# All rests of the second token half on GpSimd, in three residual products whose output is split for the next product

## The chip, the cores and the metric

One Trainium2 chip, one of its cores. The metric is the device time of one execution in microseconds; three runs of the kernel before gave a median of 4195.84 us (4190.08 to 4208.63). Engines are named as the profile names them: PE is TensorE's matmuls (PEld its weight loads), DVE is VectorE, ACT is ScalarE, POOL is GpSimd, SP is the queue that issues most DMAs. PEq, POOLq and the like are an engine's sequencer.

## What is computed

Two transformer blocks over 1024 tokens of 1024 channels, fp32. The first has an mLSTM and window-attention mixer and a convolutional GLU, the second four mixing branches with gates and a SiLU GLU. Cut to what matters here, the places where a product is added to the residual and the sum is normalised:

```python
x = x + g_a * (jnp.concatenate([y_m, y_a], axis=-1) @ w_out[l])            # "mix"
x = x + g_f * conv_glu(modulate(rmsnorm(x, norm_ffn[l]), sh_f, sc_f), ...)  # its product with w_down is "down1"
x = rmsnorm(x, final_norm)                                                  # then rmsnorm_2(x, attn_norm_g_2)
...
x = x + merged @ w_out_2[l]                                                 # "out2"
hn = rmsnorm_2(x, ffn_norm_g[l])
gu = hn @ w_up[l]
h = jax.nn.silu(gu[..., :FFN_HIDDEN]) * gu[..., FFN_HIDDEN:]
x = x + h @ w_down[l]                                                       # "down2"
return rmsnorm_2(x, final_norm_g)
```

`modulate(h, shift, scale)` is `h * (1 + scale) + shift`.

## The kernel before, in words

Channels lie on the 128 partitions (8 tiles of 128, `DK` = 8), tokens along the free dimension, in two halves of 512 (`BANK`). The kernel is a row of stages. Each is a block with its own instruction list for each engine; a block ends when all five engines have reached its end, and `end_stage` behind it clears semaphores and is a barrier of all engines.

fp32 products are made of three passes over rounded pairs. A value v is kept as hi (v rounded to the product's format, fp32r) and lo, the rest v - hi rounded in the same way; a product is hi·hi + hi·lo + lo·hi. "Rounding" is the step that makes hi, "rest" the step that makes lo.

`product_norm` is one stage: residual product, residual addition, RMS norm. It runs four times, under the names mix, down1, out2 and down2. It takes the product for the first token half, then for the second; on each half the product is summed in PSUM by PE, added to x by DVE (`take`), squared by ACT (`square`), summed over the channels by PE with a matrix of ones, and turned into a factor r by ACT (`inverse`). Then, tile by tile k = 0 to 7:

- `scale` on DVE (L1583) writes plain = x * gain * r;
- `rounding` on ACT (L1508, or L1510 where a shift is added on the way) writes hi and counts the semaphore `rounded`;
- `rest` (DVE, L1589, or L1591 with the shift; on POOL L1640) writes lo, into the same memory as plain, and needs hi of its tile;
- in down1 alone (`outer` is given, two norms follow one another) `outer_scale` on DVE (L1596) also scales x.

For the first half these steps run beside the matmuls of the second half. For the second half they run behind the last matmul of the stage, and the next stage can't begin before the block ends. The order on DVE is written out in `tiles`, the order on POOL in the block's `gpsimd` list: POOL adds the squares of half 0 (L1635, 7 additions), and in down1 it then makes the rests of tiles 1, 3, 5, 7 of half 1 (L1640).

What differs between the calls: mix has a shift and no outer; down1 has outer and no shift; out2 has neither; down2 makes no pair (`h` is None), so it has no rounding and no rest. mix, down1 and out2 save x to HBM on SP (L1462), a half at a time, and the block waits for that save too.

Behind mix and out2 stand the feed-forward stages. There POOL splits the weights (L200 rounds, L201 makes the rest) and PE's first matmul (L172) waits for it. Behind down1 stands the stage of the second block that begins with SP's loads from L2712 and a weight split at L2210 and L2212.

Of the kernel before, what the change touches and what calls it, by code (L numbers as in the profile page):

```python
# [7 lines left out]
F32 = mybir.dt.float32  # L8
F32R = mybir.dt.float32r
ALU = mybir.AluOpType  # L10
# [5 lines left out]
DK = D // P  # L16
# [1410 lines left out]
def product_norm(c, name, w, k_tiles, src, x, gate, first, bufs, h, gain, shift=None, outer=None, save=None, other=None):  # L1427

    nc = c.nc  # L1430
# [4 lines left out]
    part = lambda half: slice(half * BANK, (half + 1) * BANK)  # L1435
# [4 lines left out]
    first_loaded, saved, hi_made, lo_made, used, summed, taken, squared, added, mean_ready, mean_read, r_ready, scaled, rounded, rest_made, outer_made, squares_weighed, gains_made = (  # L1440
        c.sem(f"{name}_{n}") for n in ("first", "saved", "hi", "lo", "used", "summed", "taken", "squared", "added", "mean", "mean_read",
                                       "r", "scaled", "rounded", "rest", "outer", "weighed", "gains"))
# [9 lines left out]
    with nc.Block() as block:  # L1452
        @block.sync
        def _(sp):
            sp.dma_start(first[0][:, :, :], first[1]).then_inc(first_loaded, 16)
            for u in range(2 * K):
                if u >= 2:
                    sp.wait_ge(lo_made, u - 1)
                sp.dma_start(raw[:, u % 2, :], w[:, u % K, :]).then_inc(loaded[u % 2], 16)
            for half in saves:  # L1460
                x_ready(sp, half)
                sp.dma_start(save[1][:, :, part(half)], save[0][:, :, part(half)]).then_inc(saved, 16)  # L1462
            if saves:
                sp.wait_ge(saved, 32)
# [66 lines left out]
        def _(dve):  # L1531
            step = c.dve.on(dve)
# [47 lines left out]
            def scale(half, k):  # L1580
                r = r1(half) if outer is None else r12(half)
                dst = h[2][:, k, part(half)] if h is not None else x[:, k, part(half)]
                nc.vector.scalar_tensor_tensor(dst, x[:, k, part(half)], g(k), r, ALU.mult, ALU.mult).then_inc(scaled, 1)  # L1583

            def rest(half, k):
                dve.wait_ge(rounded, DK * half + k + 1)
                hi, plain, lo = h[0][:, k, part(half)].bitcast(F32), h[2][:, k, part(half)], h[1][:, k, part(half)]
                if shift is None:
                    ins = nc.vector.tensor_tensor(lo, plain, hi, ALU.subtract)  # L1589
                else:  # L1590
                    ins = nc.vector.scalar_tensor_tensor(lo, plain, shift(k), hi, ALU.add, ALU.subtract)  # L1591
                ins.then_inc(rest_made, 1)

            def outer_scale(half, k):
                dve.wait_ge(scaled, DK * half + k + 1)
                nc.vector.scalar_tensor_tensor(x[:, k, part(half)], x[:, k, part(half)], outer[0][:, k:k + 1], r1(half),  # L1596
                                               ALU.mult, ALU.mult).then_inc(outer_made, 1)

            def tiles(half):
                for k in range(DK + 1):  # L1600
                    if k < DK:
                        scale(half, k)
                    if k and h is not None and (half == 0 or k % 2 or outer is None):
                        rest(half, k - 1)
                    if k and outer is not None:
                        outer_scale(half, k - 1)
                    yield
# [4 lines left out]
            if outer is not None:  # L1612
                inverse(0)
            split_lo(K + R - 1)
            work = tiles(0)
            for u in range(K + R, 2 * K):
                split_lo(u)
# [8 lines left out]
            for _ in tiles(1):  # L1626
                pass

        @block.gpsimd
        def _(pool):  # L1630
            step = c.pool.on(pool)
            pool.wait_ge(squared, 1)
            for k in range(1, DK):
                pool.wait_ge(squared, k + 1)
                step(nc.gpsimd.tensor_tensor(total(0), sq(0, 0) if k == 1 else total(0), sq(0, k), ALU.add))  # L1635
            pool.nop().then_inc(added, 1)
            if h is not None and outer is not None:
                for k in range(1, DK, 2):
                    pool.wait_ge(rounded, DK + k + 1)
                    nc.gpsimd.tensor_tensor(h[1][:, k, part(1)], h[2][:, k, part(1)], h[0][:, k, part(1)].bitcast(F32), ALU.subtract).then_inc(rest_made, 1)  # L1640

        @block.tensor
        def _(pe):
# [2072 lines left out]
```

## Time and profile before

| | us |
|---|---|
| median of 3 runs | 4195.84 |
| lowest, highest | 4190.08, 4208.63 |
| the profiled execution's own time | 4197.49 |
| its span, first to last instruction | 4195.6 |
| PE busy | 3685.7 (88%) |
| DVE busy | 1439.9 (34%) |
| ACT busy | 1052.0 (25%) |
| POOL busy | 854.6 (20%) |
| mean granted TensorE clock | 0.933 |

Busy shares are averages over stages. What the change is worth has to be read at the ends of three stages, near 1023, 1824 and 3404 us of the span, where PE is idle and DVE, ACT and POOL finish the second token half. The kernel's time is the span and 1.9 us around it.

### The profile page before, as it was taken

What the parts mean: (1) busy time and instruction counts of PE and PEld (TensorE: products, weight loads), DVE (VectorE), ACT (ScalarE), POOL (GpSimd) and SP (SyncE); (2) the same over time, 40 slices, a digit from 0 to 9 for tenths busy, and PEclk for the clock granted to TensorE, in tenths of its full rate; (3) what the DMA queues carried; (4) which work ended last, traced back from release to release, by engine and by line L of the source; (5) the groups of instructions that cost most, each with busy time, mean ns of one, the idle gap of its engine ahead of it and who ended that gap; (6) DMA issues with size and microseconds to landing.
All of it is one profiled execution on the core that took longest, in us unless ns stands there. A gap on an engine that the chain in (4) does not pass through costs nothing. (4 is left out here: it accounts for less than half of the span.)

```text
span 4195.6 us, 46232 instructions
## 1 busy us (share of the span) xinstructions
PE 3685.7 (88%) x17523; PEld 2954.8 (70%) x17523; DVE 1439.9 (34%) x2084; ACT 1052.0 (25%) x1875; POOL 854.6 (20%) x680
## 2 busy tenths in 40 slices
PE   4689979977999979966999895789999779999898
PEld 3467768765888867844888674477777668888676
DVE  5244553454322334432324442134443330000343
ACT  3423421133111122310222351033333320000232
POOL 3110033111333300022222453001111113333000
PEclk7798989988999989988999997799999889999999
DMA  7610021122111122312111114222222321111322
GB/s 231 204 29 21 9 59 28 42 101 90 50 40 50 50 97 83 101 53 47 43 50 60 29 31 106 54 87 91 90 92 93 118 91 50 50 50 30 130 91 80
DMA packets 288681, 304.39 MB, mean 73 GB/s; under 512 B 28858, under 2 KB 234842, under 8 KB 287238
## 3 DMA queue, kind: packets, MB, share of 16 engines
q1 hardware_dynamic: 285880, 292.34, 22.4%
q10 hardware_dynamic: 2270, 9.25, 1.0%
q8 instruction: 95, 1.56, 0.2%
q0 software_dynamic: 384, 0.81, 0.1%
q14 instruction: 52, 0.43, 0.0%
HBM read 261.03 MB, written 40.67 MB: 72 GB/s over the span
## 5 line engine op out<-in xcount | busy, mean ns | idle before, releaser
L172 PE MATMUL ps<-h_hi_at,w_hi 128*128 128x512 f32 x1408 | 549.7, 390 | 46.2 <-POOLq L202 46.2
L172 PE MATMUL ps<-h_lo_at,w_hi 128*128 128x512 f32 x1408 | 549.3, 390 | 0.0
L172 PE MATMUL ps<-h_hi_at,w_lo 128*128 128x512 f32 x1408 | 549.0, 390 | 0.0
L172 PEld LDWEIGHTS ps<-h_hi_at,w_hi 128*128 128x128 f32 x1408 | 265.2, 188 | 102.8 <-POOLq L202 47.8
L2247 PE MATMUL ps<-xn_hi_at,w_hi 128*128 128x512 f32 x608 | 250.5, 412 | 87.8 <-POOL w_lo L2212 49.3
L172 PEld LDWEIGHTS ps<-h_lo_at,w_hi 128*128 128x128 f32 x1408 | 265.3, 188 | 55.3
L172 PEld LDWEIGHTS ps<-h_hi_at,w_lo 128*128 128x128 f32 x1408 | 265.2, 188 | 55.3
L2247 PE MATMUL ps<-xn_hi_at,w_lo 128*128 128x512 f32 x608 | 247.8, 408 | 0.0
L2247 PE MATMUL ps<-xn_lo_at,w_hi 128*128 128x512 f32 x608 | 247.2, 406 | 0.0
L200 POOL CAST w_hi<-xT 128x1024 fp32r<-128x1024 f32 x88 | 91.5, 1040 | 752.9 <-POOLq L63 752.9
L1653 PE MATMUL ps<-down_s_hi,down_w_hi 128*128 128x512 f32 x704 | 183.6, 399 | 49.4 <-ACT down_s_hi L1477 42.5
L736 PE MATMUL ps<-h_hi,stream_hi 128*128 128x512 f32 (+1 forms) x488 | 188.3, 386 | 37.4 <-POOL stream_lo L713 17.1
L201 POOL TENSOR_TENSOR w_lo<-xT,w_hi 128x1024 fp32r<-128x1024 f32 x88 | 211.6, 2404 | 7.0
L2247 PEld LDWEIGHTS ps<-xn_hi_at,w_hi 128*128 128x128 f32 x608 | 117.5, 193 | 122.5 <-POOL w_lo L2212 52.9
L3559 DVE TENSOR_TENSOR mg_w_lo<-mg_raw,mg_w_hi 128x512 fp32r<-128x512 f32 x184 | 140.5, 768 | 182.4 <-ACT mg_w_hi L3519 182.0
L3519 ACT CAST mg_w_hi<-mg_raw 128x512 fp32r<-128x512 f32 x184 | 115.0, 625 | 335.8 <-PE ps L3603 204.1
L1541 DVE TENSOR_TENSOR down_w_lo<-down_raw,down_w_hi 128x1024 fp32r<-128x1024 f32 x88 | 107.8, 1225 | 266.2 <-ACT down_s_hi L1477 265.9
L1653 PEld LDWEIGHTS ps<-down_s_hi,down_w_hi 128*128 128x128 f32 x704 | 134.3, 191 | 83.2 <-ACT down_s_hi L1477 43.3
L2107 DVE TENSOR_TENSOR hid<-ps,xT 128x1024 f32 x22 | 27.0, 1225 | 467.6 <-ACTq L2103 467.6
L736 PE MATMUL ps<-h_lo,stream_hi 128*128 128x512 f32 (+1 forms) x488 | 187.4, 384 | 0.0
L736 PE MATMUL ps<-h_hi,stream_lo 128*128 128x512 f32 (+1 forms) x488 | 186.7, 382 | 0.0
L3581 POOL TENSOR_TENSOR xT<-xT,sig 128x512 f32 x48 | 70.2, 1494 | 563.5 <-DVE sig L3550 563.5
(518 smaller groups left out, 6744.2 us busy)
## 6 DMA issues: line engine op xcount, KB each, us to landing
xT<-in_w_up SPq DMA_DIRECT2D x88, 512.0 KB, 5.0
down_raw<-in_w_down SPq DMA_DIRECT2D x88, 512.0 KB, 3.2
mg_raw<-in_w_gate SPq DMA_DIRECT2D x128, 256.0 KB, 2.6
wa<-in_w_ada SPq DMA_DIRECT2D x24, 1024.0 KB, 7.9
raw<-in_w_in SPq DMA_DIRECT2D x76, 256.0 KB, 2.9
mg_raw<-in_w_branch SPq DMA_DIRECT2D x56, 256.0 KB, 2.5
xT<-x_saved SPq DMA_DIRECT2D x3, 4096.0 KB, 12.6
stream_raw<-in_w_in SPq DMA_DIRECT2D x44, 256.0 KB, 2.8
```

The costliest lines, as they stand in the source:

```text
L172: last = nc.tensor.matmul(bank_of(s, part, n)[:, 0:size], w[:, k, :], r[:, k, at:at + size], start=(k == 0 and j == 0), stop=(k == k_tiles ...
L200: c.pool(nc.gpsimd.tensor_copy(hi, w))
L201: c.pool(nc.gpsimd.tensor_tensor(lo, w, hi.bitcast(F32), ALU.subtract))
L736: ins = nc.tensor.matmul(ps[:, self.bank + q % 2, 0:size], w[:, i % 2, k * P:(k + 1) * P], r[:, k, at:at + size], start=(x == 0), stop=(x ...
L1541: nc.vector.tensor_tensor(w_lo[:, u % R, :], raw[:, u % 2, :], w_hi[:, u % R, :].bitcast(F32), ALU.subtract)
L1653: ins = nc.tensor.matmul(c.ps[:, m, :], a[:, u % R, m * P:(m + 1) * P], b[:, u % R, :], start=(k == 0 and j == 0), stop=(k == K - 1 and j ...
L2107: c.dve(nc.vector.tensor_tensor(hid[:, bass.ds(tile, 1), :].rearrange("p o t -> p (o t)"), c.ps[:, 4 * s + 2:4 * s + 4, :].rearrange("p b ...
L2247: ins = nc.tensor.matmul(ps[:, half, :], w[:, n % 2, k * P:(k + 1) * P], x[:, 4 * kh + k, half * BANK:(half + 1) * BANK], start=(kh == 0 a ...
L3519: nc.scalar.copy(w_hi[:, s, :], w_raw[:, s, :]).then_inc(hi_ready[s], 1)
L3559: nc.vector.tensor_tensor(w_lo[:, s, :], w_raw[:, s, :], w_hi[:, s, :].bitcast(F32), ALU.subtract).then_inc(lo_ready[s], 1)
L3581: nc.gpsimd.tensor_tensor(dst, dst, sig[:, m, :], ALU.add).then_inc(added, 1)
```

## The change

The rests of the second half leave DVE in mix, down1 and out2, and POOL makes all eight of each. Where there is a shift (mix), DVE did shift and subtraction in one instruction; POOL first adds the shift to plain in place, waits for that step, and then subtracts.

```diff
@@ DVE, tiles(half)
                     if k < DK:
                         scale(half, k)
-                    if k and h is not None and (half == 0 or k % 2 or outer is None):
+                    if k and h is not None and half == 0:
                         rest(half, k - 1)
                     if k and outer is not None:
                         outer_scale(half, k - 1)
@@ POOL
             pool.nop().then_inc(added, 1)
-            if h is not None and outer is not None:
-                for k in range(1, DK, 2):
-                    pool.wait_ge(rounded, DK + k + 1)
-                    nc.gpsimd.tensor_tensor(h[1][:, k, part(1)], h[2][:, k, part(1)], h[0][:, k, part(1)].bitcast(F32), ALU.subtract).then_inc(rest_made, 1)
+            for k in range(DK if h is not None else 0):
+                pool.wait_ge(rounded, DK + k + 1)
+                plain = h[2][:, k, part(1)]
+                if shift is not None:
+                    step(nc.gpsimd.tensor_scalar(plain, plain, shift(k), None, ALU.add))
+                nc.gpsimd.tensor_tensor(h[1][:, k, part(1)], plain, h[0][:, k, part(1)].bitcast(F32), ALU.subtract).then_inc(rest_made, 1)
```

`step` lets POOL wait until the instruction's result is complete. The program's order on POOL in mix, from the sum of the squares (L1635) to the block's end (L1452); h_plain_at, h_hi_at and h_lo_at are plain, hi and lo. Before:

```order
L103 ISA
L1629 UNCONDITIONAL_BRANCH
L1635 TENSOR_TENSOR h_late<-h_late 128x512 x7
L1452 UNCONDITIONAL_BRANCH
L103 ISA
```

And of the change (the pair of L1641 and L1642 stands there eight times):

```order
L1635 TENSOR_TENSOR h_late<-h_late 128x512 x7
L1641 ISA
L1641 TENSOR_SCALAR h_plain_at<-h_plain_at,ada 128x512
L1642 TENSOR_TENSOR h_lo_at<-h_plain_at,h_hi_at 128x512
L1641 TENSOR_SCALAR h_plain_at<-h_plain_at,ada 128x512
L1642 TENSOR_TENSOR h_lo_at<-h_plain_at,h_hi_at 128x512
```

POOL gains 16 instructions and one more of kind ISA, which the compiler put ahead of the first TENSOR_SCALAR: it loads POOL's code library, waits for no semaphore and stands ahead of the wait for `rounded`.

The order on DVE in the second half of out2, from the residual addition (L1551). Before:

```order
L1551 TENSOR_TENSOR hid<-ps,hid 128x512 x8
L1583 SCALAR_TENSOR_TENSOR h_plain_at<-hid,vec,xT 128x512 x2
L1589 TENSOR_TENSOR h_lo_at<-h_plain_at,h_hi_at 128x512
L1583 SCALAR_TENSOR_TENSOR h_plain_at<-hid,vec,xT 128x512
L1589 TENSOR_TENSOR h_lo_at<-h_plain_at,h_hi_at 128x512
L1583 SCALAR_TENSOR_TENSOR h_plain_at<-hid,vec,xT 128x512
```

And of the change:

```order
L1589 TENSOR_TENSOR h_lo_at<-h_plain_at,h_hi_at 128x512 x2
L1551 TENSOR_TENSOR hid<-ps,hid 128x512 x8
L1583 SCALAR_TENSOR_TENSOR h_plain_at<-hid,vec,xT 128x512 x8
L1452 UNCONDITIONAL_BRANCH
L215 UNCONDITIONAL_BRANCH
```

DVE's eight scales now stand back to back, and its block ends behind them (the first row is the end of half 0's rests, which stay). In mix it is the same with L1591; in down1 only L1589's four go, and L1596 stays between the scales.

## Rows read from the trace of the kernel before

**Rows 1.** The page: busy time, share of the span, instructions, of three engines
```profile
PE 3685.7 (88%) x17523; PEld 2954.8 (70%) x17523; DVE 1439.9 (34%) x2084; ACT 1052.0 (25%) x1875; POOL 854.6 (20%) x680
```
**Rows 2.** Timeline, end of mix: start us, us, engine, line, op, tiles, count, [idle before]
```profile
1011.94 1.42 DVE L1583 SCALAR_TENSOR_TENSOR h_plain_at<-xT,gainx,h_late 128x512 f32<-128x512 f32 x2 [4.79 <-ACT h_late L1497]
1012.72 1.39 ACT L1510 ACTIVATE h_hi_at<-h_plain_at,ada 128x512 fp32r<-128x512 f32 x2 [0.82 <-DVE h_plain_at L1583]
1013.48 0.75 DVE L1591 SCALAR_TENSOR_TENSOR h_lo_at<-h_plain_at,ada,h_hi_at 128x512 fp32r<-128x512 f32 x1
1014.15 0.74 DVE L1583 SCALAR_TENSOR_TENSOR h_plain_at<-xT,gainx,h_late 128x512 f32<-128x512 f32 x1
...
1021.44 1.62 DVE L1591 SCALAR_TENSOR_TENSOR h_lo_at<-h_plain_at,ada,h_hi_at 128x512 fp32r<-128x512 f32 x2
...
1024.20 38.42 SPq L150 DMA_DIRECT2D xT<-in_w_up  x8
1030.26 1.04 POOL L200 CAST w_hi<-xT 128x1024 fp32r<-128x1024 f32 x1 [65.01 <-POOLq L63]
...
1033.82 0.80 PE L172 MATMUL ps<-h_hi_at,w_hi 128*128 128x512 f32 x1 [23.30 <-POOLq L202]
```
**Rows 3.** Busy time by stretch, end of mix; last columns PEclk, DMA share, GB/s
```profile
1012.00:1016.00 4.00, 0.00 (x0) 0.00 (x0) 3.87 (x6) 2.11 (x3) 0.00 (x0) 0.70 0.48 178
1016.00:1020.00 4.00, 0.00 (x0) 0.00 (x0) 4.00 (x7) 2.17 (x3) 0.00 (x0) 0.50 0.00 0
```
**Rows 4.** Timeline, end of down1
```profile
1814.79 0.74 DVE L1596 SCALAR_TENSOR_TENSOR xT<-xT,vec,hid 128x512 f32<-128x512 f32 x1
1815.00 1.66 POOL L1640 TENSOR_TENSOR xn_lo_at<-xn_plain_at,xn_hi_at 128x512 fp32r<-128x512 f32 x1 [2.60 <-ACT xn_hi_at L1508]
1815.46 1.75 DVE L1583 SCALAR_TENSOR_TENSOR xn_plain_at<-xT,vec,hid 128x512 f32<-128x512 f32 x1
...
1818.45 0.68 DVE L1589 TENSOR_TENSOR xn_lo_at<-xn_plain_at,xn_hi_at 128x512 fp32r<-128x512 f32 x1
...
1819.05 0.74 DVE L1596 SCALAR_TENSOR_TENSOR xT<-xT,vec,hid 128x512 f32<-128x512 f32 x1
...
1823.31 2.41 DVE L1596 SCALAR_TENSOR_TENSOR xT<-xT,vec,hid 128x512 f32<-128x512 f32 x2
...
1825.75 0.51 SPq L1462 DMA_DIRECT2D x_saved<-xT  x1
1833.82 0.35 SPq L2712 DMA_DIRECT2D xT<-in_rel_bias  x1
```
**Rows 5.** Timeline, end of out2
```profile
3393.92 1.41 DVE L1583 SCALAR_TENSOR_TENSOR h_plain_at<-hid,vec,xT 128x512 f32<-128x512 f32 x2 [5.21 <-ACT xT L1497]
3394.70 1.28 ACT L1508 CAST h_hi_at<-h_plain_at 128x512 fp32r<-128x512 f32 x2 [0.82 <-DVE h_plain_at L1583]
...
3402.95 1.46 DVE L1589 TENSOR_TENSOR h_lo_at<-h_plain_at,h_hi_at 128x512 fp32r<-128x512 f32 x2
...
3405.53 39.00 SPq L150 DMA_DIRECT2D xT<-in_w_up  x8
```
**Rows 6.** POOL's groups by form: busy us, mean ns, idle before
```profile
L2936 POOL TENSOR_TENSOR sb_s_lo<-sb_t,sb_s_hi 128x512 fp32r<-128x512 f32 x24 | 30.8, 1282 | 1.9
L2934 POOL CAST sb_s_hi<-sb_t 128x512 fp32r<-128x512 f32 x24 | 14.7, 613 | 43.8 <-DVE sb_t L2956 43.7
```
**Rows 7.** Timeline: POOL's chain of seven dependent additions in out2
```profile
3337.13 9.48 POOL L1635 TENSOR_TENSOR xT<-xT 128x512 f32<-128x512 f32 x7 [64.38 <-ACT xT L1483]
```
**Rows 8.** Lines L1635 and L3114 on POOL: ns min/median/max, first and last start
```profile
L1635 POOL TENSOR_TENSOR h_late<-h_late x7: 1282/1288/1297, 955.8 to 964.0; 128x512 f32<-128x512 f32 x7
...
L3114 POOLq MODIFY_POOL_CONFIG  x2: 70/72/74, 9.0 to 9.1; - x2
...
L3114 POOL TENSOR_TENSOR s_bpre<-s_bb,s_pre x1: 3686/3686/3686, 41.5 to 41.5; 128x2048 f32<-128x2048 f32 x1
L3114 POOL TENSOR_TENSOR xT<-s_bb,s_pim x1: 3697/3697/3697, 45.3 to 45.3; 128x2048 f32<-128x2048 f32 x1
```

## The prediction

> **What bounds the kernel now.** I read the page first, then the timeline at the ends of the three stages, then POOL's rows for the prices. PE is busy for 88% of the span [rows 1]: most of the kernel is matmul, and nothing in those stretches is touched, since the first halves keep their order. The changed work lies where PE has nothing left. At the end of mix [rows 2] DVE is the engine without a gap: a scale (L1583) and a rest (L1591) take turns from 1011.94 to 21.44 + 1.62, that is 1023.06. ACT's rounding (L1510) runs beside them and waits for DVE, POOL has no work. 1.14 us behind DVE's end SP issues the next stage's first load (1024.20), and POOL's split and PE's first matmul follow at 1030.26 and 1033.82. So what ends last in the block moves everything behind it one for one. The save of x is no cover: the DMA share is 0.48 up to 1016 and 0.00 from then on [rows 3], so it has landed. The clock gives no second effect: the granted clock is already 0.50, the lower level of 1.2 GHz, at 1016 to 1020 with PE idle, so a longer wait starts the next matmuls from the same level [rows 3].
>
> In down1 [rows 4] DVE is the last of the three again (23.31 + 2.41 gives 1825.72), but the last thing it does is outer_scale, then come the save, issued at 1825.75, and the next stage at 1833.82: 8.1 us in which POOL may finish for nothing. In out2 [rows 5] DVE ends with the rests at 02.95 + 1.46, that is 3404.41, and the next stage's load follows at 3405.53.
>
> **Price of a DVE instruction.** A rest begins at 1013.48 and the next scale at 1014.15, so one instruction moves DVE on by 0.67 us (its row reads 0.75, as neighbours overlap a little) [rows 2]. In down1 a rest moves DVE on by 0.60 us (1818.45 to 1819.05) [rows 4].
>
> **Price of a POOL instruction.** A subtraction of 128x512 takes 1.28 us, a rounding 0.61 us [rows 6]; a chain of seven where each waits for the last starts every (9.48 - 1.29)/6 = 1.37 us, so the wait of `step` costs 0.08 us [rows 7]. No row shows a tensor_scalar on POOL. Its lower end is the rounding (one input, no arithmetic, 0.61 us), its upper end I set at twice the subtraction, 2.56 us, since no row excludes it. It is nearest to the subtraction: it also computes in fp32, and it fetches a scalar from SBUF beside its tensor. I take 1.28 us.
>
> **POOL and DVE at once.** At 1815.00 POOL's rest begins while DVE's L1596 still runs; it takes 1.66 us, not 1.28, and DVE's next scale, begun at 1815.46, takes 1.75 us, not 0.74 [rows 4]. Each waits for the other: a rest on POOL costs DVE 1.01 us, and a scale costs a ready POOL up to its 0.67 us. I let the added tensor_scalar take turns with the scales as a subtraction does. The rule that bears on it: the Trainium skill (SBUF — State Buffer, "Who interferes with whom") lets a VectorE instruction with two SBUF inputs contend with any GpSimd instruction that reads SBUF, so a tensor_scalar would be shut out, and shut out in turn, as well. By that rule the sum stands; if only POOL's two-input instructions took turns, mix would be some 1.5 us less. No row of before shows it.
>
> **mix.** DVE: eight scales back to back from 1011.94, eight rests (8 x 0.67 = 5.4 us) gone. POOL: 16 instructions. The first rounding is there at about 1013.45 (half of L1510's pair from 1012.72) [rows 2]. POOL waits 0.5 us for the scale under way; then eight tiles of (1.28 + 0.08) + 1.28 = 2.64, 21.1 us; and five scales (k = 3 to 7) that slip in between its instructions, 0.6 us each, 3.0 us. Sum: 1013.45 + 0.5 + 21.1 + 3.0 = 1038.05, against 1023.06: **+15.0 us**. With a tensor_scalar of 0.61 us it is 8 x 0.67 = 5.4 less, +9.6; with 2.56 us 10.2 more, +25.2.
>
> The library load, a new instruction on POOL, I cost at nothing: it stands behind the last sum of squares of mix, which ends at 964.0 + 1.3 [rows 8], and the first tensor_scalar is due at 1013.45, so 48 us hide it. At the program's start it ran at 9.0 us and the first subtraction behind it at 41.5 us took 3.69 us, the second 3.70 [rows 8]: it needed at most 32.4 us and left nothing in the first call.
>
> **out2.** DVE: eight rests gone. POOL: eight subtractions, none with a step. First rounding at about 3394.70 + 0.68 = 3395.38 [rows 5]; 0.5 us wait, 8 x 1.28 = 10.2 us, five scales of 0.66, 3.3 us: 3409.4 against 3404.41, **+5.0 us**. If POOL always wins the turn: 3406.1, +1.7, the lower end; the upper end is one more scale's turn or two at most, 6.
>
> **down1.** DVE loses four rests (4 x 0.60 = 2.4 us) and is held by four more of POOL's (4 x 1.01 = 4.0 us): **+1.6 us** on the last outer_scale, and so on the save. Lower end 0.6, if the last of POOL's falls behind it, upper end 3. POOL's own last rest has the 8.1 us of the save as cover. Were that cover gone, it would cost one instruction more, 1.3 us. Who else waits: SP's save for `outer_made` alone; nothing is queued behind POOL's new waits but the block's end, and down2 makes no rests.
>
> **Sum.** 15.0 + 5.0 + 1.6 = 21.6 us on the profiled execution's own 4197.49: **4219 us**. That execution is 1.65 us above the median shown, so against the median 4195.84 the forecast is +0.5%: just at the edge of what a measurement of this kernel can tell from no change (0.5%, 21 us).
>
> **Rivals.**
> - **The tensor_scalar is cheap.** A one-input instruction that costs like the rounding, 0.61 us: +9.6 + 5.0 + 1.6 = 16.2 us, 4214 us, within 0.5%: not slower by what can be told. For it speaks that the two rows of equal shape differ by their inputs (0.61 and 1.28) [rows 6]; against it, that a rounding has no arithmetic. It decides from below 1.2 us, where the sum falls under 21 us. 
> - **The library load is not hidden**, or takes hold at the first call: between 0 and 32.4 us more, most of it covered. For it speaks only that 32 us at the start hid the only other load. The Trainium skill (GPSIMD Engine Reference, "Instruction dispatch") puts a first call behind a load at about 6 us more; that would be 4225 us.
> - **No change**, 4197 us: if something else than the block's end set the next stage. [Rows 2, 5] speak against it, the loads start 1.1 us behind DVE's end twice.
> - **Faster**: POOL would have to finish a tile of mix in less than (1023.06 - 1013.45)/8 = 1.20 us; its subtraction alone takes 1.28.
>
> **How the numbers follow.** Tensor_scalar near a subtraction: 0.42, and as its sum lies on the edge, 0.22 of it slower and 0.20 within. Dear: 0.30, slower. Cheap: 0.20, within. Load not hidden: 0.03, slower. No change: 0.03. Faster by over 0.5%: 0.02. So slower 0.22 + 0.30 + 0.03 = 0.55, within 0.5% 0.20 + 0.20 + 0.03 = 0.43, faster 0.02. Range: lower ends 9.6 + 1.7 + 0.6 = 11.9 give 4209, and as a new median may lie lower than the profiled execution, as here by 1.65 us, and the runs themselves spread by more, 4206; upper ends 25.2 + 6 + 3 = 34.2 give 4232. I take 4206 to 4232.
>
> **What would show it.** In the profile after: DVE's last scale in mix ends before POOL, POOL's last L1642 near 1038, the next stage's first load 1.1 us behind it; a mean of L1641's tensor_scalar near 1.3 us; DVE's scales of 1.75 us between POOL's in all three stages; POOL last in out2 at 5 us behind the old end; down1's save 1.6 us later. The forecast is wrong if a tensor_scalar's row reads near 0.6 or over 2, if scales aren't held up, if the ISA's load shows up as POOL idle behind 1013.5, or if anything outside the three ends moves by more than 2 us.

## The result

The changed kernel takes 4217.27 us (median of 18 runs, 4204.72 to 4226.61) against 4196.85 us for the kernel before in the same runs (18 runs, 4187.17 to 4209.77): a ratio of 1.0045, 95% interval 1.0034 to 1.0055. The medians lie 20.4 us apart, the ratio makes it some 19 us; either is just inside the 0.5% (21 us) that the prediction called the edge of what can be told. The forecast was 4219 us, in a range of 4206 to 4232. The profiled execution has a span of 4216.0 us, 20.4 us more than before.

The page of the profile shows little of it. PE, DVE and ACT are as busy as before, POOL has 44 us more (before: [rows 1]):

```profile
PE 3688.5 (87%) x17523; PEld 2956.8 (70%) x17523; DVE 1436.9 (34%) x2064; ACT 1051.5 (25%) x1875; POOL 898.8 (21%) x708
```

The end of mix, timeline of the changed kernel, to be set beside [rows 2] (start us, us, engine, line, op, tiles, count):

```profile
1012.22 7.19 DVE L1583 SCALAR_TENSOR_TENSOR h_plain_at<-xT,gainx,h_late 128x512 f32<-128x512 f32 x8 [4.79 <-ACT h_late L1497]
1013.01 2.71 ACT L1510 ACTIVATE h_hi_at<-h_plain_at,ada 128x512 fp32r<-128x512 f32 x4 [0.82 <-DVE h_plain_at L1583]
1013.83 2.49 POOL L1641 TENSOR_SCALAR h_plain_at<-h_plain_at,ada 128x512 f32<-128x512 f32 x1 [48.30 <-ACT h_hi_at L1510]
1016.40 1.36 POOL L1642 TENSOR_TENSOR h_lo_at<-h_plain_at,h_hi_at 128x512 fp32r<-128x512 f32 x1
1017.75 2.00 POOL L1641 TENSOR_SCALAR h_plain_at<-h_plain_at,ada 128x512 f32<-128x512 f32 x1
1019.83 1.26 POOL L1642 TENSOR_TENSOR h_lo_at<-h_plain_at,h_hi_at 128x512 fp32r<-128x512 f32 x1
1021.06 1.56 POOL L1641 TENSOR_SCALAR h_plain_at<-h_plain_at,ada 128x512 f32<-128x512 f32 x1
1022.71 1.26 POOL L1642 TENSOR_TENSOR h_lo_at<-h_plain_at,h_hi_at 128x512 fp32r<-128x512 f32 x1
1023.95 1.56 POOL L1641 TENSOR_SCALAR h_plain_at<-h_plain_at,ada 128x512 f32<-128x512 f32 x1
...
1037.14 1.26 POOL L1642 TENSOR_TENSOR h_lo_at<-h_plain_at,h_hi_at 128x512 fp32r<-128x512 f32 x1
...
1039.58 14.60 SPq L150 DMA_DIRECT2D xT<-in_w_up  x6
```

DVE is done at 1019.41. POOL is then at its second tile, goes on alone at 2.89 us a tile (1021.06 to 1023.95), and ends at 1038.40; the next stage's first load follows 1.18 us behind. Three of the eight scales are held up, the others take 0.74 or 0.75 us. The first and the third of these run beside POOL's tensor_scalars, the second beside a subtraction:

```profile
1014.88 1.10 DVE L1583 SCALAR_TENSOR_TENSOR h_plain_at<-xT,gainx,h_late 128x512 f32<-128x512 f32 x1
1016.56 1.75 DVE L1583 SCALAR_TENSOR_TENSOR h_plain_at<-xT,gainx,h_late 128x512 f32<-128x512 f32 x1
1018.24 1.17 DVE L1583 SCALAR_TENSOR_TENSOR h_plain_at<-xT,gainx,h_late 128x512 f32<-128x512 f32 x1
```

The ends of down1 and out2, the same view, to be set beside [rows 4] and [rows 5]:

```profile
1825.61 1.41 DVE L1583 SCALAR_TENSOR_TENSOR xn_plain_at<-xT,vec,hid 128x512 f32<-128x512 f32 x2
...
1827.09 5.06 POOL L1642 TENSOR_TENSOR xn_lo_at<-xn_plain_at,xn_hi_at 128x512 fp32r<-128x512 f32 x3 [135.55 <-ACT xn_hi_at L1508]
1827.61 1.75 DVE L1583 SCALAR_TENSOR_TENSOR xn_plain_at<-xT,vec,hid 128x512 f32<-128x512 f32 x1
...
1829.28 1.75 DVE L1596 SCALAR_TENSOR_TENSOR xT<-xT,vec,hid 128x512 f32<-128x512 f32 x1
...
1841.95 1.40 DVE L1596 SCALAR_TENSOR_TENSOR xT<-xT,vec,hid 128x512 f32<-128x512 f32 x2
...
1842.76 1.72 POOL L1642 TENSOR_TENSOR xn_lo_at<-xn_plain_at,xn_hi_at 128x512 fp32r<-128x512 f32 x1 [1.28 <-ACT xn_hi_at L1508]
1843.38 0.51 SPq L1462 DMA_DIRECT2D x_saved<-xT  x1
1851.44 0.35 SPq L2714 DMA_DIRECT2D xT<-in_rel_bias  x1
...
3411.31 10.45 DVE L1583 SCALAR_TENSOR_TENSOR h_plain_at<-hid,vec,xT 128x512 f32<-128x512 f32 x8 [5.21 <-ACT xT L1497]
...
3412.79 12.53 POOL L1642 TENSOR_TENSOR h_lo_at<-h_plain_at,h_hi_at 128x512 fp32r<-128x512 f32 x8 [48.69 <-ACT h_hi_at L1508]
...
3426.49 14.57 SPq L150 DMA_DIRECT2D xT<-in_w_up  x6
```

In out2 the eight scales take 10.45 us, not 8 x 0.67 = 5.4: five of them are held up by 1.01 us each. In down1 the last rest on POOL (1842.76) begins behind the last outer scales' start (1841.95 for the last two) and ends under the save.

A measure for all that follows is the **end of a stage**: from the first scale of the second half to the next stage's first load. Kernels that leave a stage alone repeat it within 0.03 us, while whole executions spread by some 20 us.

| kernel | mix | down1 | out2 |
|---|---|---|---|
| before | 12.26 | 25.34 | 11.61 |
| changed | 27.36 | 25.83 | 15.18 |
| difference | +15.10 | +0.49 | +3.57 |

The three differences make 19.2 us, which fits the measured ratio (0.0045 x 4197 = 18.9).

### The profile page after: what moved, and what is told of

Its sections match the earlier page's. It is cut to its first block and busy times, and to the rows that moved or that the text cites. A ratio compares the mean times of both kernels' runs of the same rounds, so it can differ in the third digit from the quotient of the medians.

```text
span 4216.0 us, 46242 instructions
## 1 busy us (share of the span) xinstructions
PE 3688.5 (87%) x17523; PEld 2956.8 (70%) x17523; DVE 1436.9 (34%) x2064; ACT 1051.5 (25%) x1875; POOL 898.8 (21%) x708
```

## The experiments

**mix alone.** The rests of the second half go to POOL in mix only.

```diff
-if k and h is not None and half == 0:
+if k and h is not None and (half == 0 or (shift is None and (k % 2 or outer is None))):
...
-for k in range(DK if h is not None else 0):
+for k in (range(DK) if shift is not None else range(1, DK, 2) if h is not None and outer is not None else ()):
```

> Only mix hands its eight rests to GpSimd; down1 and out2 stay as before. I read each stage from its second half's first scale to the next stage's first load (before: mix 12.3, down1 25.3, out2 11.6 us; changed kernel: 27.4, 25.8, 15.2). Theory (the three stage ends add up and nothing else moves): mix 27.4, down1 25.3, out2 11.6, and the whole +15 us on before, a ratio of 1.0036. Rival (a good part of the loss lies outside the ends, or the stages act on each other): the ends read the same but the ratio is nearer to 1.0045, or below 1.002.

Measured: mix 27.37, down1 25.31, out2 11.61. The ends add up as the theory has it. The whole gave a ratio of 1.0045, interval 1.0032 to 1.0059, which holds the theory's 1.0036 and the rival's 1.0045 alike, so the whole time doesn't tell them apart. The ends read as the theory has them and don't act on each other; what the whole has beyond the 15 us lies within its interval.

**No shift add.** POOL's tensor_scalar in mix is left out, so lo lacks the shift there.

```diff
-                if shift is not None:
-                    step(nc.gpsimd.tensor_scalar(plain, plain, shift(k), None, ALU.add))
```

> The changed kernel without GpSimd's tensor_scalar in mix: the shift is left out of the rest there, so lo lacks it, and the library load goes as well. Theory (mix costs what two GpSimd instructions per tile cost, 1.56 + 0.08 us of which is the tensor_scalar): mix behaves like out2, 15.2 to 15.6 us from first scale to next load, not 27.4; down1 25.8 and out2 15.2 unchanged. Rival (mix is long because GpSimd and VectorE shut each other out, whatever the instruction): mix stays over 20 us.

Measured: mix 15.19, down1 25.83, out2 15.17. mix is now out2's twin. The tensor_scalar and what hangs on it cost 12.2 of the 15.1 us; turns between POOL and DVE are not what makes mix long.

**Shift by a tensor_tensor.**

```diff
-step(nc.gpsimd.tensor_scalar(plain, plain, shift(k), None, ALU.add))
+step(nc.gpsimd.tensor_tensor(plain, plain, shift(k).to_broadcast([P, BANK]), ALU.add))
```

> The changed kernel with the shift added by a GpSimd tensor_tensor that reads the shift column broadcast along the tokens, in place of the tensor_scalar. Theory (the tensor_scalar is the dearer instruction, 1.56 against 1.28 us): mix falls by 8 x 0.28 = 2.2 us, less up to 0.7 us for more turns with VectorE, to some 25.2 to 25.9 us. Rival (two inputs always cost more than one on GpSimd, the broadcast one too): mix is 27.4 or more.

Measured: mix 23.75, a gain of 3.6 us and more than the theory's 1.5 to 2.2. Line L1641 in its profile (ns min/median/max):

```profile
L1641 POOL TENSOR_TENSOR h_plain_at<-h_plain_at,ada x8: 1034/1038/1484, 1000.5 to 1019.1; 128x512 f32<-128x512 f32 x8
```

An addition whose second input is one column, read again and again, takes 1.04 us, not the 1.26 us of two full tensors: 8 x (1.56 - 1.04) = 4.2 us, less 0.6 us. That fits more turns with DVE, whose eight scales took 9.76 us there and 7.19 us in the changed kernel. Of the ways to add the column that were tried here, the tensor_scalar on POOL is the dearest.

**Library load exposed.** One more wait and a semaphore instruction stand ahead of the load, so that it can't run before the first rounding.

```diff
+if shift is not None:
+    pool.wait_ge(rounded, DK + 1)
+    pool.nop().then_inc(added, 1)
 for k in range(DK if h is not None else 0):
```

> The changed kernel with one more wait on GpSimd, for the first rounding of the second half, ahead of the library load in mix, so that the load can no longer run in the 48 us before. Theory (the load is a real cost that is hidden in the changed kernel): mix grows by the load's own time, more than 2 us and at most 32 us; by the figure of the Trainium skill (GPSIMD Engine Reference, Instruction dispatch) it would be an estimated 6 us. Rival (nothing is loaded, since the library is resident): mix stays at 27.4 us.

Measured: mix 27.36, the same. The lines of L1644, which is L1641 in the changed kernel:

```profile
L1644 POOL TENSOR_SCALAR h_plain_at<-h_plain_at,ada x8: 1562/1563/2302, 1017.1 to 1038.6; 128x512 f32<-128x512 f32 x8
L1644 POOLq MODIFY_POOL_CONFIG  x2: 7/9/11, 1017.0 to 1017.0; - x2
```

The two instructions ran at 1017.0, on the path, in 7 and 11 ns, where the program's first pair took 70 and 74 ns [rows 8]; in the changed kernel, at 965.7, the pair takes 7 and 11 ns too. The first tensor_scalar behind it took 2.30 us, against 2.49 in the changed kernel, so no cost shows up in the first call either. My theory falls: there was nothing to hide. That the library was resident already fits this, but no run here switched libraries, so it is not shown. The 6 us that the Trainium skill gives (GPSIMD Engine Reference, "Instruction dispatch") is for a freshly loaded kernel; no run here shows one on the path.

**GpSimd behind the roundings.** In all three stages POOL's rests wait for all eight roundings.

```diff
-                pool.wait_ge(rounded, DK + k + 1)
+                pool.wait_ge(rounded, 2 * DK)
                 plain = h[2][:, k, part(1)]
```

> The changed kernel, but GpSimd begins its eight rests of each stage only when all eight roundings are there. Theory (turns cost VectorE 1.01 us each, and GpSimd's chain is the longer one): out2's scales take 5.4 us, not 10.5, GpSimd starts 6.1 us behind the first scale and needs 8 x 1.24 = 9.9 us, so out2 reads 17.2 us against 15.2. In mix 6.1 + 8 x 2.88 + 1.2 = 30.4 us against 27.4. In down1 VectorE's sixteen take 10.6 us, the save is issued at once and GpSimd's rests end 10.7 + 9.9 us behind the first scale (they start behind the last rounding, near 10.4): 21.5 us against 25.8. Rival (VectorE's long scales come from something else than GpSimd's turns): the scales read 1.75 us still and down1 does not fall.

Measured: mix 30.55, down1 21.17, out2 17.08, each within 0.4 us. DVE's scales take 0.74 us again. In down1 the save is issued 10.7 us behind the first scale, not 17.8 us, and the end falls by 4.7 us though POOL's rests all come later:

```profile
1826.79 10.26 POOL L1642 TENSOR_TENSOR xn_lo_at<-xn_plain_at,xn_hi_at 128x512 fp32r<-128x512 f32 x8 [144.19 <-ACT xn_hi_at L1508]
1827.41 0.51 SPq L1462 DMA_DIRECT2D x_saved<-xT  x1
1837.86 0.35 SPq L2714 DMA_DIRECT2D xT<-in_rel_bias  x1
```

The save alone would have let the next stage begin at some 1835.5 (1827.41 and the 8.1 us of before); here POOL's last rest, which ends at 1837.05, sets the end. In mix and out2 the early start of POOL is worth 3.2 and 1.9 us in spite of the turns.

**Adds first.** In mix POOL makes its eight tensor_scalars, then its eight subtractions.

```diff
+if shift is not None:
+    for k in range(DK):
+        pool.wait_ge(rounded, DK + k + 1)
+        plain = h[2][:, k, part(1)]
+        step(nc.gpsimd.tensor_scalar(plain, plain, shift(k), None, ALU.add))
 for k in range(DK if h is not None else 0):
```

> The changed kernel, but in mix GpSimd makes all eight tensor_scalars first and its eight subtractions behind them, so that VectorE's scales meet tensor_scalars alone. Theory (a tensor_scalar holds VectorE much less than a subtraction does: in the changed kernel the scale beside the first one took 1.10 us and the one beside the second 1.17 us, against 1.75 us beside a subtraction): scales 3 to 7 take 1.1 to 1.2 us each at most, the eight take some 7 us or less, and mix reads about 27 us. Rival (any GpSimd instruction that reads SBUF holds it to its end, 1.56 us): VectorE's scales take 1.9 to 2.3 us each beside them and the eight take over 10 us.

Measured: mix 26.97. The scales in its timeline, and POOL's two groups; then the two scales that were held up:

```profile
1003.80 6.17 DVE L1583 SCALAR_TENSOR_TENSOR h_plain_at<-xT,gainx,h_late 128x512 f32<-128x512 f32 x8 [4.79 <-ACT h_late L1497]
1005.41 14.29 POOL L1641 TENSOR_SCALAR h_plain_at<-h_plain_at,ada 128x512 f32<-128x512 f32 x8 [50.50 <-ACT h_hi_at L1510]
1019.78 9.80 POOL L1645 TENSOR_TENSOR h_lo_at<-h_plain_at,h_hi_at 128x512 fp32r<-128x512 f32 x8
```

```profile
1006.46 1.10 DVE L1583 SCALAR_TENSOR_TENSOR h_plain_at<-xT,gainx,h_late 128x512 f32<-128x512 f32 x1
1008.14 1.17 DVE L1583 SCALAR_TENSOR_TENSOR h_plain_at<-xT,gainx,h_late 128x512 f32<-128x512 f32 x1
```

Beside tensor_scalars the eight scales take 6.17 us; beside subtractions, in out2 of the changed kernel, 10.45 us; alone, in mix of the kernel with GpSimd behind the roundings, 5.39 us. DVE is done at 1009.97, so its scales met the first three tensor_scalars alone, not all eight. The first held a scale for 0.35 us, the second for 0.43 us, the third none, 0.8 us in all. It is POOL that pays: the first tensor_scalar took 2.49 us, not 1.56, as in the changed kernel. Why a tensor_scalar lets scales through and a subtraction doesn't is not shown.

**Shift by ScalarE.** ACT adds the shift in place behind each rounding, POOL only subtracts.

```diff
 for k in range(DK):
     rounding(1, k)
+    if shift is not None:
+        act.wait_ge(rounded, DK + k + 1)
+        plain = h[2][:, k, part(1)]
+        nc.scalar.activation(plain, plain, ACT.Identity, bias=shift(k), scale=1.0).then_inc(shifted, 1)
...
+                if shift is not None:
+                    pool.wait_ge(shifted, k + 1)
                 plain = h[2][:, k, part(1)]
-                if shift is not None:
-                    step(nc.gpsimd.tensor_scalar(plain, plain, shift(k), None, ALU.add))
```

> The changed kernel with the shift added in mix by ScalarE, in place behind each rounding (0.72 us), instead of by GpSimd; GpSimd then subtracts as in the changed kernel. Theory (the tensor_scalar is the price of mix, and ScalarE has room): mix reads what the kernel without the add reads, 15.2 us, and up to 1.3 us more if ScalarE's 8 x 1.4 us becomes the chain: 15.2 to 16.5 us, a total 11 to 12 us below the changed kernel's 27.4. Rival (ScalarE's second pass delays the roundings so far that GpSimd starves): over 19 us.

Measured: mix 15.43 (1004.96 to 1020.39), 11.9 us below the changed kernel with the same output. Of the forms tried with POOL's rests and the same output it is the shortest, and still 3.2 us above before.

**out2 split in halves.** From the kernel before; POOL makes the rests of tiles 1, 3, 5, 7 in out2 too.

```diff
-if k and h is not None and (half == 0 or k % 2 or outer is None):
+if k and h is not None and (half == 0 or k % 2 or shift is not None):
...
-if h is not None and outer is not None:
+if h is not None and shift is None:
     for k in range(1, DK, 2):
```

> From the kernel before: in out2 GpSimd makes the rests of tiles 1, 3, 5, 7 and VectorE the others, as down1 has it. Theory (turns): VectorE has 12 instructions of 0.66 us or so and is held 3 to 4 times for 1.01 us, so out2 ends 0.8 to 1.8 us later than before, 12.4 to 13.4 us against 11.6. Rival (half the rests on an idle engine shorten the end): 4 x 0.61 = 2.4 us less, some 9.2 us.

Measured: out2 13.81, 2.2 us slower, somewhat more than expected. Its timeline shows why half the rests on an idle engine don't help:

```profile
3399.53 2.42 DVE L1583 SCALAR_TENSOR_TENSOR h_plain_at<-hid,vec,xT 128x512 f32<-128x512 f32 x2
3399.73 1.66 POOL L1640 TENSOR_TENSOR h_lo_at<-h_plain_at,h_hi_at 128x512 fp32r<-128x512 f32 x1 [1.28 <-ACT h_hi_at L1508]
...
3401.87 0.68 DVE L1589 TENSOR_TENSOR h_lo_at<-h_plain_at,h_hi_at 128x512 fp32r<-128x512 f32 x1
...
3404.81 0.68 DVE L1589 TENSOR_TENSOR h_lo_at<-h_plain_at,h_hi_at 128x512 fp32r<-128x512 f32 x1
...
3405.62 1.26 POOL L1640 TENSOR_TENSOR h_lo_at<-h_plain_at,h_hi_at 128x512 fp32r<-128x512 f32 x1 [1.28 <-ACT h_hi_at L1508]
3408.34 1.02 SPq L150 DMA_DIRECT2D xT<-in_w_up  x2
```

A pair of scales beside a POOL rest takes 2.42 us, 1.0 us more than the 1.41 us of a pair alone, for a rest that DVE makes in 0.6 us: three such pairs for four rests put DVE's end 0.5 us later (10.96 us behind the first scale, 10.49 before). And the last rest, on POOL, takes 1.26 us at the very end and ends 1.4 us behind DVE, which my sum had left out. The last 0.3 us lie between that end and the load (1.46 us, 1.12 before).

**down1 on VectorE.** From the kernel before; in down1 DVE makes all rests, in the old order.

```diff
-if k and h is not None and (half == 0 or k % 2 or outer is None):
+if k and h is not None:
...
-if h is not None and outer is not None:
+if False:                          # POOL's list: no rests
     for k in range(1, DK, 2):
```

> From the kernel before: in down1 VectorE makes all eight rests, in the old order between the scales, GpSimd none. Theory (a rest on GpSimd holds VectorE for 1.01 us, one on VectorE takes it 0.61 us, so the split of before already loses): four rests moved back give 4 x 0.4 = 1.6 to 1.8 us, 23.6 us from first scale to next load against 25.3. Rival (the split of before shares the work and gains): 4 x 0.61 = 2.4 us more, 27.7 us.

Measured: down1 23.70, 1.6 us less. So the split of before already lost.

**down1 with late rests.** The same, with POOL's rests gone, but the second half's rests stand behind the last outer scale.

```diff
-if k and h is not None and (half == 0 or k % 2 or outer is None):
+if k and h is not None and (half == 0 or outer is None):
...
 for _ in tiles(1):
     pass
+for k in range(DK if h is not None and outer is not None else 0):
+    rest(1, k)
```

> From the kernel before: in down1 GpSimd makes no rests; VectorE does all scales and outer scales of the second half first, then all eight rests, while the save of x is on its way. Theory (the end of down1 is set by the last outer scale plus the save's 8.1 us, and rests on either engine ahead of it only delay it): the last outer scale comes 16 x 0.66 = 10.6 us behind the first scale, the eight rests take 4.9 us under the save, and first scale to next load is 18.7 us, not 25.3; the whole is 6.6 us faster, a ratio of 0.9984. Rival (the end is set by the last rest, wherever it is): 10.6 + 4.9 + 1.1 plus nothing gained from the save, or the save takes longer beside VectorE: 20 us or more.

Measured: down1 18.77, as worked out; the whole 0.9978 of before, interval 0.9965 to 0.9990. In its timeline the eight rests run under the save:

```profile
1814.34 1.41 DVE L1596 SCALAR_TENSOR_TENSOR xT<-xT,vec,hid 128x512 f32<-128x512 f32 x2
...
1815.66 4.90 DVE L1589 TENSOR_TENSOR xn_lo_at<-xn_plain_at,xn_hi_at 128x512 fp32r<-128x512 f32 x8
1815.77 0.51 SPq L1462 DMA_DIRECT2D x_saved<-xT  x1
1823.83 0.35 SPq L2714 DMA_DIRECT2D xT<-in_rel_bias  x1
```

**Outer scales first.** From the kernel with late rests: in the second half of down1 the outer scales come before the scales too, and the scale works from their result (gain and factor of the second norm alone). The rests stay at the end, on DVE. The main lines of the edit:

```diff
+if half == 1:                      # in inverse, ahead of the second factor
+    dve.wait_ge(r_ready, 3)
+    for k in range(DK):
+        outer_scale(1, k)
...
-nc.vector.scalar_tensor_tensor(dst, x[:, k, part(half)], g(k), r, ALU.mult, ALU.mult)
+nc.vector.scalar_tensor_tensor(dst, x[:, k, part(half)], by, r, ALU.mult, ALU.mult)   # by: outer[1] in half 1
```

> From the kernel whose down1 ends with eight rests on VectorE under the save: in the second half of down1 VectorE now makes the eight outer scales first, as soon as the first norm's factor is there, and takes the second norm's scale from the result (gain and factor of the second norm alone, one multiplication of factors less). Theory (the end is the later of last outer scale + 8.1 us and last rest + 1.1 us): outer scales end 0.7 + 5.3 us behind the first norm's factor, the save lands under the scales and rests, and the end is set by VectorE: first outer scale to next load 5.3 + 5.3 + 4.9 + 1.1 = 16.6 us; since the first outer scale comes some 2 us earlier than the first scale did, down1 ends 4 us earlier than with the late rests and 10 to 11 us earlier than before, a ratio of 0.9975 on before. Rival (the save is slower beside VectorE, or a wait for a factor takes the place): first outer scale to next load 18.5 us or more, no gain over the late rests.

Measured: first outer scale to next load 16.30 us. The whole is 4179.88 us (6 runs) against 4196.2 us, 0.9962 of before, interval 0.9949 to 0.9975: faster than the kernel before and the changed one. Its timeline:

```profile
1794.20 5.39 DVE L1606 SCALAR_TENSOR_TENSOR xT<-xT,vec,hid 128x512 f32<-128x512 f32 x8
...
1799.50 5.39 DVE L1592 SCALAR_TENSOR_TENSOR xn_plain_at<-xT,vec,hid 128x512 f32<-128x512 f32 x8
1799.62 0.51 SPq L1462 DMA_DIRECT2D x_saved<-xT  x1
...
1804.80 4.90 DVE L1598 TENSOR_TENSOR xn_lo_at<-xn_plain_at,xn_hi_at 128x512 fp32r<-128x512 f32 x8
1810.50 0.35 SPq L2724 DMA_DIRECT2D xT<-in_rel_bias  x1
```

The save, issued 5.4 us after the first outer scale, needs until an estimated 1807 (8.06 us from save to next load elsewhere, of which some 1.1 us is the block's end); DVE's last rest ends at 1809.70 and now sets the end. Counted from the same ACT instruction (L1492 of the second half, at 1792.07 here and 1804.12 before) to the next load it is 18.43 us against 29.70: 11.3 us less. That is a ratio of 0.9973, inside the interval but near its upper end; what the whole gained beyond it, some 5 us, is not explained.

## Why the prediction was right or wrong

- **The bound** was read rightly. What ends last in the block moves the rest of the kernel: every end that an edit left alone kept its length within 0.03 us, and the three changed ends add up to the whole. The clock gave no second effect that counts: the 300 matmuls behind mix's end took 69.8 us before and 70.8 in the changed kernel, and 69.9 to 70.7 in four kernels that left mix alone. In down1 the step from the last outer_scale to the save holds as well, as the kernel with late rests shows.
- **mix, +15.0 forecast, +15.10 measured: right in sum, wrong in two terms that cancel.** The tensor_scalar takes 1.56 us, not the 1.28 us taken from the subtraction: 8 x 0.28 = 2.2 us more. And DVE's scales cost POOL 1.5 us in all (from 1013.83 to 1038.40 are 24.6 us, eight tiles of 2.89 us are 23.1), not 3.5: the step that let the tensor_scalar take turns like a subtraction was wrong. A scale held by it loses 0.35 or 0.43 us, others beside it nothing, and not 1.01 us; a single scale in mix, beside a subtraction, reads 1.75 us. So DVE was done after 7.19 us, early enough to leave POOL alone for six of its eight tiles. (The subtraction at 1.24 us takes 0.3 us off, and POOL's first start and the load came some 0.15 us later than in the sum.) The kernel with the adds first shows the same by itself. That the sum came out is luck: with the 3.5 us of turns mix would have lost 17.1 us.
- **The rule on the shared port.** The Trainium skill (SBUF — State Buffer, "SBUF: two separate sides") has the pair of ports that VectorE and GpSimd share held for the whole instruction. For the subtraction the trace agrees: a rest on POOL costs a scale 1.01 us in every stage. For the tensor_scalar the measurement differs, at most 0.43 us for an instruction of 1.56 us, and it decides.
- **out2, +5.0 forecast, +3.57 measured.** The term that was mis-sized is the turn: I charged POOL a scale's full 0.66 us, and 0.5 us for the scale under way. POOL's eight subtractions took 12.53 us; at 1.24 us from start to start they are 9.9, which leaves 2.6 us for that first scale and five turns, where I had 3.8: with 0.5 us for the first, 2.1 us for the five, 0.4 each. That is 1.2 us of the 1.4 us; the subtraction at 1.24 us instead of 1.28 gives 8 x 0.04 = 0.3 us, and the way to the first subtraction and to the load takes 0.1 back. Why a turn costs POOL less than a whole scale is open.
- **down1, +1.6 forecast, +0.49 measured.** The lower end, with its reason: the last rest on POOL falls behind the last outer scale, so seven rests hold DVE, not eight: 3 x 1.01 - 4 x 0.61 = 0.6 us.
- **The library load** at nothing: right in size, wrong in reason. The 48 us hid nothing; the pair takes 7 and 11 ns on the path too. And the two rows of 3.7 us that I called subtractions [rows 8] are multiplications of 128x2048, which say nothing of a tensor_scalar's first call.
- **The rivals.** Cheap tensor_scalar, 0.61 us: the row reads 1.56. Dear, up to 2.56 us: from my 1.28 us it is some 0.2 of the way there. The Trainium skill (GPSIMD Engine Reference, "Elementwise — side-by-side cycle accounting") gave a one-input loop an estimated 0.77 us; for this instruction the trace reads twice that, 3.05 ns an element of a partition, dearer than two full inputs (1.26 us, 2.46 ns).
- **The signs.** POOL's last subtraction in mix ended at 1038.40, where I had it near 1038, for the reason above. A tensor_scalar near 1.3 us: it reads 1.56, and 1.73 in the mean with the two that were stretched. Scales of 1.75 us in all three stages: in mix there is one. POOL 5 us behind the old end in out2, and down1's save 1.6 us later: 3.6 and 0.5 us.
- **The chances.** I gave 0.55 to slower by over 0.5% and 0.43 to within; at 1.0045 it is within, and the sum was 21.6 us where 19.2 came. On an edge like this the two halves of one case had to share its chance, and the side with the more weight lost by some 2 us.

## What to carry to other kernels

At the end of a stage, ask what the last engine waits for before asking which engine is idle: here a save behind the last write of x was the bound in down1, and work that isn't needed for the save belongs behind it. Half the work on an idle GpSimd was no gain beside VectorE's scales: a subtraction there took VectorE 1.01 us to spare it 0.6. And splitting one VectorE instruction with a scalar slot into two GpSimd ones cost more than any turn: the tensor_scalar alone was 12.2 of 19.2 us. Where executions of one kernel differ by some 20 us, judge a change by the length of its own stage's end.

## What the runs showed that I had not expected

- A GpSimd tensor_scalar of 128x512 with its scalar from SBUF takes 1.56 us, a tensor_tensor with one input broadcast from a column 1.04 us, with two full inputs 1.26 us, and a rounding 0.61 us [rows 6].
- The tensor_scalar holds a scale for 0.35 or 0.43 us, where a subtraction holds one for 1.01 us, and is itself stretched, to 2.49 us once and 2.00 us once. The tensor_tensor with a broadcast column lies between: scales beside it took 1.52 or 1.53 us, 0.78 more than alone.
- The pair MODIFY_POOL_CONFIG, which the compiler put ahead of the first tensor_scalar, takes 7 and 11 ns in the middle of the program.
- The first 1000 us, which no kernel touched, differ more between executions than most of these changes do. mix's last scales began at 1012.22 in the changed kernel's profile and at 998.92 with the shift by tensor_tensor. Busy time from 200 to 400 us, the changed kernel first, then the other (PE, PEld, DVE, ACT, POOL; the last three numbers are the granted clock, DMA share and GB/s):

```profile
200.00:400.00 200.00, 179.17 (x961) 140.35 (x960) 88.15 (x136) 57.37 (x133) 26.91 (x29) 0.89 0.13 34
```

```profile
200.00:400.00 200.00, 179.29 (x1021) 139.34 (x1021) 93.45 (x147) 60.72 (x141) 27.46 (x30) 0.94 0.12 34
```

PE is busy for the same 179 us, but does 961 matmuls at a mean granted clock of 0.89 and 1021 at 0.94. Why the clock differs there was not tried. The difference of 60 matmuls is worth some 12 us at the 0.21 us that one takes in this stretch on average (200 us by 961).
